# A two-layer decoder trunk on one core: index scores, key selection and the output product in a new order

## The edit

- The index products follow the projection tiles directly: block 1's third pair stands behind the tile qi 3, the others behind q 0 to q 3; `k` is projected before `q` 3; `gelu` stands in the list right behind `k` 0 and its index products. The samples' head weights `wr` follow qi 3.
- The samples' index products and score sums (`si`, `sc`) stand at the start of the logits, where they were behind `o1` 4. `Qzi` is laid out by itself, early (`spread(Qzi, qi, "qi")`), `Qz` later; `qz_ready` now counts both, and `Qzi`, `rls` and `wr` lie elsewhere in `phase`.
- Each block's logits go in two halves (`lg(b, h)`, `logits(b, half)`). Dense tiles are dealt out anew: `gg` and `ga` between logits of blocks 0 and 1, an `o1` or `oa` tile within `att(b)` behind the first transposition, and so on.
- The rounds of the selection are dealt out anew on DVE, and the samples' rounds (`samples(n)`) are mixed in from the first `gated` on; they end before the logits of block 3.
- `oa` covers the columns 0 to 383 and `ob` 384 to 543, in place of 272 and 272.

Of the old order of DVE the removed lines are left out below, but for the layout of the samples' queries.

```diff
-        cut = Cut(ph, 8192)
+        cut = Cut(ph, 12608 + 2048)
         Qzi = cut(256).rearrange("p (b a i t) -> p b a i t", b=NB, a=2, i=4)
-        Qz = cut(256).rearrange("p (b a i t) -> p b a i t", b=NB, a=2, i=4)
         rls = cut(SK)
         wr = cut(2 * NS).rearrange("p (r y) -> p r y", r=2)
+        cut = Cut(ph, 8192)
+        Qz = cut(256).rearrange("p (b a i t) -> p b a i t", b=NB, a=2, i=4)
         scs = cut(SK)
         nms = [cut(4) for _ in range(2)]
-        wks = Cut(ph, 10240)(SK + 7)
-        nss = Cut(ph, 11264)(SK)
+        wks = cut(SK + 7)
+        nss = cut(SK)
...
-        WIN_ORDER += [("qi", i) for i in range(4)] + [("q", i) for i in range(4)] + [("k", 0)]
+        WIN_ORDER += [("qi", i) for i in range(4)] + [("q", i) for i in range(3)] + [("k", 0), ("q", 3)]
+        SPLIT = 384
...
+            late = {("q", 0): [("ix", 1, 3), ("ix", 2, 0)], ("q", 1): [("ix", 2, 1), ("ix", 2, 2)], ("q", 2): [("ix", 2, 3), ("ix", 3, 0)],
+                    ("k", 0): [("ix", 3, 1), ("ix", 3, 2), ("gelu",)], ("q", 3): [("ix", 3, 3)]}
...
             return {("u", 2): bt(1), ("u", 3): kd(1) + g(0), ("vw", 0): [("y", 0, 0), ("g", 1, 0)],
-                    ("qi", 0): [("y", 0, 1), ("g", 1, 1)], ("qi", 1): [("ix", 1, 0)], ("qi", 2): [("y", 1, 0), ("ix", 1, 1)],
-                    ("qi", 3): [("y", 1, 1)] + ix(1, 1), ("q", 0): ix(2, 0), ("q", 1): ix(2, 1),
-                    ("q", 2): ix(3, 0), ("q", 3): ix(3, 1)}
+                    ("qi", 0): [("y", 0, 1), ("g", 1, 1)], ("qi", 1): ix(1, 0), ("qi", 2): [("y", 1, 0)],
+                    ("qi", 3): [("y", 1, 1), ("ix", 1, 2), ("wr",)], **late}
...
-            steps += [("gelu",)] + lg(0) + [("gg", 0), ("ga", 0)] + lg(1) + [("exp", 0), ("gg", 1), ("norm", 0), ("ga", 1), ("exp", 1)]
-            steps += att(0) + [("gg", 2), ("norm", 1), ("ga", 2)] + att(1) + lg(2) + [("gg", 3), ("ga", 3), ("exp", 2)]
-            steps += [("o1", 0), ("o1", 1), ("norm", 2), ("o1", 2)] + att(2) + lg(3)
-            steps += [("o1", 3), ("o1", 4), ("wr",), ("si", 0), ("o1", 5), ("sc", 0), ("si", 1), ("exp", 3), ("o1", 6), ("sc", 1), ("o1", 7)]
-            steps += [("oa", m) for m in range(4)] + [("norm", 3)] + att(3) + [("oa", m) for m in range(4, 8)]
-            steps += [("sl", 0), ("sl", 1), ("sexp", 0), ("sexp", 1), ("spt", 0), ("spt", 1), ("spv", 0), ("spv", 1)]
-            steps += [("ob", m) for m in range(8)]
+            steps += [("si", 0)] + lg(0, 0) + [("gg", 0), ("sc", 0), ("si", 1), ("ga", 0), ("sc", 1)] + lg(0, 1)
+            steps += [("gg", 1), ("ga", 1), ("exp", 0)] + lg(1, 0) + [("gg", 2), ("norm", 0)] + lg(1, 1) + [("ga", 2), ("gg", 3)]
+            steps += att(0, ("ga", 3)) + [("exp", 1), ("o1", 0), ("norm", 1), ("o1", 1)] + att(1, ("o1", 2))
+            steps += lg(2, 0) + [("o1", 3)] + lg(2, 1) + [("exp", 2), ("o1", 4), ("o1", 5), ("norm", 2), ("o1", 6)] + att(2, ("o1", 7))
+            steps += lg(3, 0) + [("oa", 0)] + lg(3, 1) + [("exp", 3)] + [("oa", m) for m in (1, 2, 3)] + [("norm", 3)]
+            steps += att(3, ("oa", 4), ("oa", 5)) + [("sl", 0), ("sl", 1), ("sexp", 0), ("sexp", 1), ("oa", 6)]
+            steps += [("spt", 0), ("spt", 1), ("oa", 7), ("spv", 0), ("spv", 1)] + [("ob", m) for m in range(8)]
...
+                        cols = slice(SPLIT, T) if h else slice(0, SPLIT)
                         for kc in range(4):
-                            last = mm(pair[s][:, 512 * h:512 * h + T // 2], w[:, 128 * kc:128 * kc + 128],
-                                      cat[:, 4 + kc, T // 2 * h:T // 2 * h + T // 2], start=(kc == 0), stop=(kc == 3))
+                            last = mm(pair[s][:, 0:cols.stop - cols.start], w[:, 128 * kc:128 * kc + 128],
+                                      cat[:, 4 + kc, cols], start=(kc == 0), stop=(kc == 3))
...
+                        pe.wait_ge(qz_ready, 2 * l + 2)
...
-                    o = acc[:, m, T // 2 * h:T // 2 * h + T // 2]
-                    V.tensor_tensor(o, o, pair[s][:, 512 * h:512 * h + T // 2], ALU.add).then_inc(emptied[s], 1)
+                    o = acc[:, m, SPLIT:T] if h else acc[:, m, 0:SPLIT]
+                    V.tensor_tensor(o, o, pair[s][:, 0:T - SPLIT if h else SPLIT], ALU.add).then_inc(emptied[s], 1)
...
-                link(V.memset(Qzi, 0.0))
-                link(V.memset(Qz, 0.0))
-                rounds(3)
-                logits(0)
...
+                def spread(dst, src, name):
+
+                    if name == "qi":
+                        for part in range(2):
+                            full(("y", 0, part))
+                    link(V.memset(dst, 0.0))
+                    for i in range(4):
+                        dve.wait_ge(emptied[at[("w", name, i)][0]], at[("w", name, i)][1])
+                    for a in range(2):
                         for i in range(4):
                             ins = V.tensor_copy(dst[64 * a:64 * a + 64, :, a, i, :],
                                                 src[64 * a:64 * a + 64, i, SEQ:T].rearrange("p (t b) -> p b t", b=NB))
-                ins.then_inc(qz_ready, 1)
...
+                score(1, 0), score(1, 1)
+                spread(Qzi, qi, "qi")
+                head_weights()
+                score(1, 2), score(1, 3)
+                score(2, 0)
+                rounds(4)
+                score(2, 1)
                 rounds(2)
+                score(2, 2)
+                rounds(4)
+                score(2, 3)
+                through()
+                score(3, 0)
+                rounds(6)
+                score(3, 1)
+                rounds(1)
+                score(3, 2)
+                rounds(4)
+                score(3, 3)
+                logits(0, 0)
+                spread(Qz, q, "q")
+                rounds(7)
                 gated(0)
+                sample_scores()
+                rounds(1)
+                logits(0, 1)
+                rounds(1)
+                samples(1)
+                rounds(2)
+                samples(1)
+                gated(1)
+                rounds(1)
                 invert(0)
+                logits(1, 0)
                 rounds(2)
+                logits(1, 1)
+                rounds(2)
+                gated(2)
+                rounds(2)
+                samples(2)
+                gated(3)
+                rounds(3)
+                first_half(0)
                 invert(1)
                 rounds(3)
+                first_half(1)
+                rounds(1)
+                samples(2)
+                rounds(1)
+                first_half(2)
+                rounds(1)
+                samples(1)
+                logits(2, 0)
+                samples(2)
+                first_half(3)
+                logits(2, 1)
+                samples(3)
+                first_half(4)
+                samples(2)
                 invert(2)
                 first_half(5)
+                samples(2)
                 first_half(6)
+                samples(1)
+                first_half(7)
+                logits(3, 0)
+                second_half(0, 0)
+                logits(3, 1)
+                second_half(1, 0)
+                second_half(2, 0)
                 invert(3)
...
-                first_half(7)
-                for m in range(8):
-                    for _ in range(1 if m < 4 else 2):
-                        next(sampled)
...
+                for m in range(3, 6):
                     second_half(m, 0)
...
+                    second_half(6 + r, 0)
```

88 lines of the change are left out of this document (34 added, 54 removed).

## The program it belongs to

```python
u, q, k, v, q_idx, k_idx, w_idx = split_columns(x @ w_in)
ssm_out, h_re, h_im = s5_mixer(u, h0_re, h0_im, *ssm_params)      # scan, GELU, GLU
attn_out = attend(q, k, v, q_idx, w_idx, k_idx)
mixed = jnp.concatenate([ssm_out, attn_out], axis=-1) @ w_out
x = layer_norm(ALPHA * x + mixed, ln1_g, ln1_b)
# attend, in blocks of 128 prompt positions and for the samples:
s = relu(einsum(q_idx, k_idx));  scores = einsum(s, w_idx) * IDX_SCALE   # 8 index heads
idx = top_k(where(causal, scores, -inf), 128)                            # 129 for a sample
out = softmax(q . k[idx] + bias[idx]) . v[idx]
```

## The kernel as it stood

| | |
|---|---|
| median of three runs | 2203.8 us (2196.79 to 2204.49) |
| the profiled execution's own time | 2202.2 us |
| its span in the trace | 2200.3 us |
| mean granted TensorE clock | 0.933 of full speed |
| PE busy | 1997.3 us (91%) |
| DVE, ACT, POOL busy | 710.7 (32%), 388.2 (18%), 229.8 us (10%) |

### Profiler output for the unedited kernel

How to read it: one execution, slowest core, us unless ns; L and a number is a source line. 1 busy time by engine, 2 the same in 40 slices (tenths; PEclk the granted TensorE clock), 3 DMA queues, 4 the chain that set the end, 5 groups by cost and what they waited for, 6 DMA issues and landing times.

```text
span 2200.3 us, 29826 instructions
## 1 busy us (share of the span) xinstructions
PE 1997.3 (91%) x11318; PEld 1678.7 (76%) x11318; DVE 710.7 (32%) x1872; ACT 388.2 (18%) x745; POOL 229.8 (10%) x413
## 2 busy tenths in 40 slices
PE   6999787889999999999899787879999999999974
PEld 4787444668888888887787544668899999999972
DVE  5886565231160100002756465242000000000005
ACT  5212523020100000001312523030100100011013
POOL 1223300200000033200211000001000000000110
PEclk8999899699999999999999899679999999999995
DMA  4535313221222143321335113104468777887851
GB/s 165 148 70 161 118 45 102 111 110 58 76 68 92 46 112 118 114 76 39 94 98 141 42 34 101 59 28 157 155 207 278 239 256 242 296 281 268 285 214 56
DMA packets 94494, 294.81 MB, mean 134 GB/s; under 512 B 22295, under 2 KB 23031, under 8 KB 94179
## 3 DMA queue, kind: packets, MB, share of 16 engines
q1 hardware_dynamic: 71218, 223.88, 30.7%
q0 software_dynamic: 23152, 69.17, 10.8%
HBM read 265.45 MB, written 37.77 MB: 138 GB/s over the span
## 4 chain that ended last, share of the span: by engine, by line
PE 79%; DVE 6%; ACT 3%; issue 3%; DMA 1%; POOL 0%; DVEq 0%; POOLq 0%; ACTq 0%; SPq 0%
PE pair L766 39%; PE pair L1160 24%; PE pair L975 3%; PE pair L788 2%; PE pair L1022 1%; PE pair L936 1%; DVE phase L1740 1%; DVE cst L1739 1%; PE pair L922 1%; PE pair L1035 1%; PE pair L944 1%; PE pair L1113 1%; PE pair L1152 1%; DVE phase L1498 1%; PE pair L819 1%
## 5 line engine op out<-in xcount | busy, mean ns | idle before, releaser
L766 PE MATMUL pair<-x_res,ring 128*128 128x272 f32 (+2 forms) x2816 | 671.3, 400 | 23.3 <-ACT x_res L1234 12.2
L766 PEld LDWEIGHTS pair<-x_res,ring 128*128 128x128 f32 x2816 | 541.2, 193 | 147.4 <-issue 29.6
L1160 PE MATMUL pair<-phase,ring 128*128 128x136 f32 (+5 forms) x4224 | 539.5, 291 | 10.1 <-issue 8.0
L1160 PEld LDWEIGHTS pair<-phase,ring 128*128 128x128 f32 x4224 | 536.6, 191 | 12.3 <-issue 10.7
L766 PE MATMUL pair<-phase,ring 128*128 128x272 f32 x832 | 194.3, 393 | 2.0 <-DVE mark L2006 2.0
L766 PEld LDWEIGHTS pair<-phase,ring 128*128 128x128 f32 x832 | 157.8, 190 | 35.3 <-DVE mark L2006 2.9
L2038 DVE TENSOR_TENSOR phase<-sg,pair 128x136 f32<-128x136 f32 (+5 forms) x88 | 27.2, 309 | 364.1 <-ACT sg L1441 364.1
L2003 DVE TENSOR_TENSOR phase<-sg,pair 128x544 f32<-128x544 f32 x22 | 15.9, 722 | 264.3 <-PE pair L766 264.3
L1441 ACT ACTIVATE sg<-pair 128x136 f32<-128x136 f32 (+5 forms) x88 | 25.9, 294 | 328.9 <-PE pair L1160 328.9
L766 PE MATMUL pair<-acc,ring 128*128 128x272 f32 x256 | 68.2, 430 | 2.8 <-ACT acc L1327 2.8
L2041 DVE COPY phase<-pair 128x272 f32<-128x272 f32 (+5 forms) x32 | 15.0, 467 | 170.4 <-PE pair L1160 170.4
(11 more groups left out here) (381 smaller groups left out, 1866.1 us busy)
## 6 DMA issues: line engine op xcount, KB each, us to landing
ring<-w_gu_t SPq DMA_DIRECT2D x220, 512.0 KB, 4.3
ring<-w_dn_t SPq DMA_DIRECT2D x80, 704.0 KB, 5.3
ring<-w_in_t SPq DMA_DIRECT2D x28, 512.0 KB, 4.1
phase<-page_stage POOLq DMA_DIRECT2D x6, 2048.0 KB, 12.3
ring<-w_out_t SPq DMA_DIRECT2D x48, 256.0 KB, 2.7
ring<-w_ple_t SPq DMA_DIRECT2D x16, 640.0 KB, 5.9
gathered_x<-q POOLq DMA_DIRECT2D x9, 512.0 KB, 8.2
rbias<-f_scratch POOLq DMA_DIRECT2D x2, 2048.0 KB, 9.7
```

The lines of the kernel that those rows point to most:

```text
L766: last = mm(pair[s][0:rows, 512 * half:512 * half + b - a], w(kc), rhs(kc)[:, a:b], start=(i == 0), stop=(i == len(kcs) - 1))
L1160: last = mm(pair[s][:, 512 * j:512 * j + CAPS[e]], w[:, 128 * kc:128 * kc + 128], src[:, kc, :], start=(kc == 0), stop=(kc == kn_ - 1))
```

## Timing with the edit

Change in run time: -2.7%.

The changed kernel takes 2141.6 us (median of 4, 2139.8 to 2149.7) where the kernel before took 2202.8 beside it (4 runs): a ratio of 0.9734, 95% interval 0.9708 to 0.976, 61 us less. Timed once more on another chip it had 2135.1 us (5 runs) against 2199.3: 0.9712, 0.9699 to 0.9725. So it is faster by 61 to 64 us, where 75 were predicted. The time lies in the predicted range, 2106 to 2156, with the first timing just above what was called the likeliest case (2117 to 2141) and the second in it; the size of the gain was overrated by about a sixth.

A forecast was written before the change was run, and what follows sets the result against it. PE bounds the kernel, losing time to idle waits and half clock. Keeping 151 us of work plus 30.4 of new losses saves 38.6 us in layer 0; with 36.5 in layer 1, 75 us, hence 2129 us, range 2106 to 2156.

The forecast's parts named there:

- the likeliest case: Whole kernel: the case forecast at 2129 us, with its own range from 2117 to 2141 and a chance of 0.57.
- as walked: DVE's new order, layer 0: block 0's logits near 226, pair3 freed near 238.7, search over near 315, samples' logits near 358.
- The ledger of layer 0: Last index product to layer norm: 220.45 us, of it 45.4 idle, 24.1 half clock, 151 work kept; new losses 30.4.
- `pair3` and the clock behind it: Second half of block 0's logits: a wait of 4.6 us for `pair3` plus 1.9 of clock, 6.5.
- Norm waits: Waits for scaled exponentials of blocks 1 to 3, 1.8, 3.8 and 3.2 us, and 1.5 for `o1` 6: 10.3.
- Hand-backs: Short waits inside `att`, at the samples' exponential and transposition, and ahead of `ob` and the layer norm: 6.0 us together.
- Clock in the value products and the first `ob` tiles: Samples' value products partly at half clock, 5.7 us, and the first `ob` tiles, 2.0: 7.6 per layer.
- If the fill holds up the last three, some 3 us: Layer 0's `ob`: the zero fill of `gathered_x` may delay the last three weight tiles, some 3 us.
- the 10 us at half clock around block 3's logits: Kernel before, layer 0: 7.7 of these 10 us were called wait, and some 2.5 us counted as half-clock surcharge.
- The split: 384 + 160 columns: same PE work, longer `oa` tiles fill waits for exponentials, shorter tail, `ob` to layer norm about 12 us.
- Nothing behind the layer norms changes its own waits: Past both layer norms: waits stay as before, since they depend on staging that POOL does long before; no saving counted.
- The rival with the clock up in the value products: Samples' value products stay at full clock: 7.6 us less per layer, 2114 us; chance 0.15.

The follow-up runs named there:

- Experiment 3: The changed kernel with the samples' search moved back behind block 3's logits on DVE: 2162.7 us, 0.9821 of the kernel before.
- Experiment 7: The changed kernel with 2, 3 and 3 added 512-column products that compute nothing, ahead of the norm waits of blocks 1, 2 and 3: 2132.8 us, 0.9698.
- Experiment 6: The changed kernel with the zero fill of the gathered rows held until the layer norm has been written: 2132.6 us, 0.9686.
- experiments 1 and 2: 1: the changed kernel with the split at 272 + 272 again, 2139.7 us; 2: the kernel before with only the split at 384, 2200.8 us.
- (10): Changed kernel with second gate tile and fifth `oa` tile moved earlier, zero fill held behind the layer norm, idle-filling products for blocks 1 and 2: 2115.9 us.
- experiment 12: The kernel of (10) with the last `oa` tile moved between the two halves of the samples' value products: 2115.1 us, 0.9606.
- experiment 11: The changed kernel with two 512-column products that compute nothing ahead of each of the eight value groups: 2161.3 us, 0.9836.

## Afterwards

### Why the prediction was right, and where its size was off

**The mechanism held.** The order of DVE's work went as walked: block 0's logits at 225.89 (near 226), `sample_scores` at 237.81 (238.7), the search's end at 316.2 (near 315), the samples' logits at 361.75 (near 358), with 0.70 us of wait. No wait exceeds 6 us between the projection and the layer norm. Experiment 3 shows by itself that the 13.9 us hung on the place of the samples' rounds: putting them back brings 9.5 of them back. That the three others (7.7, 7.3 and 4.8 us) went because of DVE's new order and the halved logits is argued from the walk; no run takes these parts of the change back one by one.

**The ledger of layer 0, term by term.** New losses, predicted 30.4:
- `pair3` and the clock behind it, 6.5: measured 3.57 of wait, 2.3 of clock (9.94 less 7.60) and 0.4 on the logits, 6.3. Right. It was to be the largest wait; in layer 0 block 2's, 3.58, is longer by a hair.
- Norm waits, 1.8 + 3.8 + 3.2 + 1.5 = 10.3: measured 2.18, 3.58, 3.31 and 1.0, 10.1. Right.
- Hand-backs, 6.0: the remaining short waits sum to 6.7. Right.
- Clock in the value products and the first `ob` tiles, 7.6: the value products took 16.6 us (374.42 to 391.0) where eight groups at the full 1.34 make 10.7, so 5.9, near the predicted 5.7. (Both figures behind the 5.7 were low: 15.3 for 16.6, and half of 19.19, 9.6, for 10.7.) `ob` had 13.5 us of work. Its granted clock was 0.50 for the first 5.9 us and for the last tile, 2.47 us: half of each, 4.1 or so, where 2.0 stood. 10.0 in all.
- **Missing: the clock behind the norm waits.** The prediction added 1.9 to the wait for `pair3` and nothing to the three of the same length: the copies at 313.41 took 1.94 for 1.06, the tile behind them 4.33 for 3.83, the `oa` tile 4.44 for 2.75: 3.1. Experiment 7 shows that it is these idle stretches.
- **Missing: the weights of `ob`.** "If the fill holds up the last three, some 3 us" was named and left out of the sum: 2.5. Experiment 6 shows the fill as the cause.

Together 38.7 instead of 30.4. From the end of the last index product, 220.10, to the layer norm at 409.33 are 189.2 us; less 38.7 that leaves 150.5 for PE's work, where the prediction had 151 and 0.4. So the work was right, and the losses were too small by 8.3: the clock behind the norm waits, `ob`'s clock and its weights are 7.7 of it. The layer norm comes 7.6 later than the 401.7 that follows from the prediction. Layer 1's stretch became 33.5 us shorter (1149.56 to 1378.54), where 36.5 were predicted.

This is the ledger of one execution. In the second profile the norm waits are the same, but the clock behind them costs 6.0 instead of 3.1 (the tile behind block 2's takes 5.90 for 3.83), and the clock falls in the samples' logits too, which cost 4.8 more with the tile behind them; no term of the prediction has that.

One reading in the prediction's own ledger is off, though its number is not. Of the 10 us at half clock around block 3's logits 7.7 were put down to the wait, which would leave 2.3 of work and half of that as surcharge, not 2.5. The trace of before has the granted clock at 1.00 until 310 us, well into the wait, and at 0.51 for all 5.85 us of logits from 314.58 to 320.43: 2.9.

**The split** was credited with filling waits and a shorter tail. The ledger never gave it a number of its own, and experiments 1 and 2 give it nought in both surroundings: `ob` to the layer norm took 17.2 us in this trace and 15.3 in the second, not 12. With the fill out of the way it took 11.7 (experiment 6), 12.5 (10) and 12.7 (12). Whether the split pays there was not tried.

**"Nothing behind the layer norms changes its own waits"** is right for the waits, wrong for the clock. In the profiled execution the PE products at L824 came behind an idle 1.74 us and took 12.24 us; in the second profile of the same kernel they came behind 2.27 and took 6.72. The first lost 5.5 us there and 6.4 more from the two layer norms of layer 0 to what follows them (20.14 for 16.44 and 19.09 for 16.43); its 2149.7 was also the longest of its four times. Of all fourteen traces here one more has the fall at this place, that of experiment 3. Of the two profiles, in order of time, that of the first and that of the second:

```profile
1059.50 12.24 PE L824 MATMUL pair<-phase 64*16 64x128 f32 x64 [1.74 <-DVE mark L1613]
```

```profile
1054.67 6.72 PE L824 MATMUL pair<-phase 64*16 64x128 f32 x64 [2.27 <-DVE mark L1613]
```

The second profile's span, 2133.5, is 66.8 us under that of before, close to what the two layers' stretches gained in the first (31 + 33.5).

**The rival with the clock up in the value products,** 2114 us, didn't come: PE busy for 16.6 us, and the clock fell to 0.50 all the same. Products of 512 columns among them held it (experiment 11). By the Trainium skill's page "TensorE: Matmul & The Clock Gate", section "What's actually happening", activity releases the half rate. For the dense work of this case the trace agrees (a granted clock of 1.00 from 500 to 1000 us, PE 98.8 to 100 of each 100 us busy), for the 32-column products it doesn't.

### What to carry to other kernels

When an order is dealt out anew so that one long wait becomes several of 2 to 4 us, price each of these with the clock behind it: here each cost up to 3 us beyond itself. Filling the idle time with dense products, even ones that compute nothing, removed that, though by itself it was too little to be told apart in the whole time. Put dense tiles ahead of a wait, not behind it, and spread them before the clock has fallen: the tile that raised it again ran at half speed (5.11 us for 2.75 in experiment 12). Making the tail's compute shorter moved nothing here, while its weights came late beside a bulk fill that could wait.

### What the runs showed that I had not expected

- PE without idle time let its clock fall: in eleven traces, all of the new order but experiment 11's, layer 0's value products started at 1.00 and went to 0.50 after 3.2 to 5.6 us of 32-column products (windows above for one). With two 512-column products ahead of each group they stayed at 1.00 for 24 us.
- The same program, the same place, an idle time of 1.74 or 2.27 us: once the clock fell to 0.50 for most of 12 us, once it stayed. The shorter idle had the fall, so the length of the last wait alone doesn't decide; what does was not settled. The times of one kernel spread over 3 to 16 us here.
- Edits of 2 to 4 us each could hardly be told apart singly, but four of them gave 19 us together. The idle time that useful work took over is some 11 of it (1.2 and 1.8 at `pair3` in the two layers, 2.6 at block 3 in each, 2.5 of weights in layer 0); the other 8 are the remainder, put down to the clock and not shown singly.
